# Layer one's order tables: one projection step between each two sets of 32x32 products

**Trace summary.** The page is one execution under the profiler, slowest core; times in us unless marked ns, Lnnn a source line. Parts: engine busy times, 40 slices in busy tenths (PEclk is TensorE's granted clock), DMA queues, the critical chain, the costliest instruction groups (busy, mean ns, idle before and its releaser), DMA issues.

```text
span 1762.4 us, 38758 instructions
## 1 busy us (share of the span) xinstructions
PE 1664.6 (94%) x16172; PEld 1267.4 (72%) x16172; DVE 1235.5 (70%) x2231; ACT 806.0 (46%) x1505; POOL 795.9 (45%) x713
## 2 busy tenths in 40 slices
PE   5899999999989899999999999999999999999997
PEld 5677776777776668757777777787777778777766
DVE  7578878988879788269997777535887436355553
ACT  3544444454443273365544444434767433444443
POOL 3534334344342245457883222544545545544433
PEclk9999999999999999999999999999999999999998
DMA  7212311312313123212221111123222232433312
GB/s 305 95 63 74 110 54 70 121 51 74 121 51 133 38 96 125 96 48 73 84 96 49 37 37 37 61 96 108 72 84 71 82 99 81 140 115 117 109 57 90
DMA packets 51902, 155.12 MB, mean 88 GB/s; under 512 B 5888, under 2 KB 12032, under 8 KB 51600
## 3 DMA queue, kind: packets, MB, share of 16 engines
q1 hardware_dynamic: 51728, 152.65, 25.6%
HBM read 150.50 MB, written 2.13 MB: 87 GB/s over the span
## 4 chain that ended last, share of the span: by engine, by line
PE 66%; DVE 20%; ACT 5%; issue 4%; POOL 2%; DVEq 0%; POOLq 0%; ACTq 0%
PE bank L524 16%; PE bank L528 14%; PE bank L525 14%; PE bank L1272 7%; PE bank L2360 3%; DVE ya L1599 2%; DVE best L2468 2%; DVE lru_xc L2852 2%; DVE score L2471 2%; PE bank L3077 1%; PE bank L1230 1%; PE bank L2390 1%; PE bank L3092 1%; DVE probs_t L2515 1%; PE bank L570 1%
## 5 line engine op out<-in xcount | busy, mean ns | idle before, releaser
L498 POOL TENSOR_TENSOR w_lo<-raw,w_hi 128x512 fp32r<-128x512 f32 (+2 forms) x434 | 578.6, 1349 | 603.2 <-ACT w_hi L480 591.7
L524 PE MATMUL bank<-h_hi,w_hi 128*128 128x512 f32 x1368 | 578.1, 423 | 10.2 <-ACT h_hi L973 2.5
L528 PE MATMUL bank<-h_lo,w_hi 128*128 128x512 f32 x1368 | 543.3, 397 | 10.8 <-DVE h_lo L941 6.3
L525 PE MATMUL bank<-h_hi,w_lo 128*128 128x512 f32 x1368 | 541.5, 396 | 0.0
L480 ACT ACTIVATE w_hi<-raw 128x512 fp32r<-128x512 f32 (+2 forms) x434 | 248.1, 603 | 252.7 <-PE bank L528 172.0
L524 PEld LDWEIGHTS bank<-h_hi,w_hi 128*128 128x128 f32 x1368 | 260.9, 191 | 100.2 <-issue 34.0
L528 PEld LDWEIGHTS bank<-h_lo,w_hi 128*128 128x128 f32 x1368 | 260.7, 191 | 77.1 <-DVE h_lo L941 11.4
L525 PEld LDWEIGHTS bank<-h_hi,w_lo 128*128 128x128 f32 x1368 | 261.5, 191 | 57.4 <-issue 9.3
L1599 DVE SCALAR_TENSOR_TENSOR ya<-padded,vecs,ya 128x512 f32<-128x512 f32 x240 | 214.2, 893 | 3.9
L3153 DVE CUSTOM_DVE_ANT_0 fox_probs<-bank,fox_keybias 128x128 f32<-128x128 f32 (+3 forms) x64 | 28.9, 488 | 84.7 <-PE bank L3077 84.4
L524 PE MATMUL bank<-own_hi,w_hi 128*128 128x512 f32 x208 | 82.9, 398 | 1.6 <-ACT own_hi L973 1.6
(11 more groups left out here) (412 smaller groups left out, 2826.8 us busy)
## 6 DMA issues: line engine op xcount, KB each, us to landing
raw<-even_in SPq DMA_DIRECT2D x57, 512.0 KB, 3.7
raw<-odd_in SPq DMA_DIRECT2D x39, 512.0 KB, 3.2
raw<-ada SPq DMA_DIRECT2D x32, 512.0 KB, 4.0
raw<-fox_in SPq DMA_DIRECT2D x25, 512.0 KB, 3.3
raw<-lru_in SPq DMA_DIRECT2D x24, 512.0 KB, 3.2
ada_first<-ada SPq DMA_DIRECT2D x16, 512.0 KB, 13.7
raw<-even_out SPq DMA_DIRECT2D x16, 512.0 KB, 3.3
raw<-odd_out SPq DMA_DIRECT2D x16, 512.0 KB, 3.3
```

Of the source, the lines that this page charges most:

```text
L498: e.tensor_tensor(k.w_lo[s % NSPLIT][:, at], k.raw[n % NRAW][:, at], k.w_hi[s % NSPLIT][:, at].bitcast(F32), ALU.subtract).then_inc(*did(" ...
L524: e.matmul(out, hi[:, w], x[i][0], start=start and i == 0, stop=False, skip_group_check=True)
L525: e.matmul(out, lo[:, w], x[i][0], start=False, stop=False, skip_group_check=True)
L528: m = e.matmul(out, hi[:, w], x[i][1], start=False, stop=stop and i == kt - 1, skip_group_check=True)
```

**Old kernel.**

| what | value |
|---|---|
| median of 3 runs | 1766.29 us (1761.8 to 1767.38) |
| profiled execution, its time | 1764.11 us |
| its span | 1762.4 us |
| TensorE busy | 1664.6 us, 94% of the span |
| VectorE busy | 1235.5 us, 70% |
| ScalarE busy | 806.0 us, 46% |
| GpSimd busy | 795.9 us, 45% |
| chain that ended last | TensorE 66%, VectorE 20%, ScalarE 5% |
| one tap of the convolution on VectorE (line 1599) | 893 ns mean, 240 times |
| TensorE clock granted, mean | 0.977 |

**Task.**

```python
z = h @ even_w_in[j]
a_val, a_glu, a_gate, r, k, v, wd, ad, b_gate = split_cols(z, EVEN_SIZES)
ya = conformer_conv(a_val, a_glu, conv_w[j], conv_vec[j]) * jax.nn.silu(a_gate)
yb = rwkv7_mix(r, k, v, wd, ad, ...).astype(h.dtype) * jax.nn.silu(b_gate)
out = jnp.concatenate([ya, yb], axis=-1) @ even_w_out[j]

def rwkv7_step(state, inp):
    r_t, w_t, k_t, v_t, kk_t, a_t = inp
    sa = jnp.einsum('bhvk,bhk->bhv', state, -kk_t)
    state = (state * w_t[:, :, None, :]
             + sa[..., None] * (kk_t * a_t)[:, :, None, :]
             + v_t[..., None] * k_t[:, :, None, :])
    y = jnp.einsum('bhvk,bhk->bhv', state, r_t)
    return state, y
```

**Change tried.** Only the three tables change. On TensorE `r0` to `r6` are spread one by one between `tB`, the sets and `merge0`, where before most of the sets stood back to back; `off1` and `merge1` move later or earlier by one projection step. In the last pair, which has no next pair to project, steps of the gate and of the convolution's gate (`gate4` to `gate7`, `cg00`) are spread in the same way. On VectorE `ada0` moves ahead of the first square, `ada1` ahead of `merge0`, and taps move between the adds. On ScalarE `f_square` moves ahead of `decay`, `k_copy` and `sq2` ahead of `wk0`, and `U0` ahead of `wr1`; on GpSimd `below` ahead of `wk0`. In the last pair `tB`'s copy on VectorE moves up to just behind `sq1`. No instruction is added or taken away.

```diff
 ORDER = {
     "tensor": """
         tA mm0 bonus_sum' tV k0 w_up gate0' k1 k2 k3 gate1' gate2' gate3' f_sum2 k4 k5 gate4' mm1 N gate5' gate6' k6
-        gate7' k7 Z sq1 tK tB sq2 sq2p sq3 sq3p r0 r1 sq4 r2 r3 r4 off0 r5 r6 merge0 kk_sum r7 off1 v0 v1
-        v2 v3 merge1 v4 v5 v6 v7 PAt U0 PA G C glu0 glu1 chain1 glu2 chain2 glu3 chain3 glu4 glu5 glu6 glu7 chain4
+        gate7' k7 Z sq1 tK tB r0 sq2 r1 sq2p r2 sq3 r3 sq3p r4 sq4 r5 off0 r6 merge0 kk_sum r7 v0 off1 v1
+        v2 merge1 v3 v4 v5 v6 v7 PAt U0 PA G C glu0 glu1 chain1 glu2 chain2 glu3 chain3 glu4 glu5 glu6 glu7 chain4
         val0 val1 chain5 val2 val3 val4 val5 val6 chain6 val7 U Y y""",
     "vector": """
-        mm0 val_done' tV tap0 tap25' cum tap26' tap27' powers tap28' tap29' f_norm mm1 N tap30' N_t carry tap1 tap2
-        sq1 tap3 tB tap4 sq2 sq2p k_lerp sq3p f_out tap5 sq4 ada0 tap6 turn0 tap7 tap8 merge0 tap9 ada1 turn1 tap10
-        tap11 tap12 tap13 tap14 tap15 merge1 tap16 PAt tap17 G tap18 C tap19 chain1 chain2 ada2 chain3 kk_norm tap20
+        mm0 val_done' tV tap0 tap25' cum tap26' tap27' powers tap28' tap29' f_norm mm1 N tap30' N_t carry ada0 sq1 tap1 tB tap2 sq2 tap3 sq2p k_lerp tap4 sq3p f_out tap5 sq4 turn0 ada1 merge0 turn1
+        tap6 tap7 tap8 tap9 merge1 tap10 tap11 tap12 PAt tap13 tap14 tap15 tap16 tap17 G tap18 C tap19 chain1 chain2 ada2 chain3 kk_norm tap20
         ada3 chain4 A chain5 B r_lerp chain6 R U rk v_lerp tap21 tap22 tap23 tap24 V""",
     "scalar": """
-        tA wval0' wval1' decay f_square f_log f_root powers wgate0' wgate1' before rate gate_done' N sq1 Z wk0 k_copy wk1 sq2
-        tK sq3 off0 kk_sq off1 kk_root r_copy wr0 wr1 wv0 v_copy U0 PA wv1 wglu0 V glu_done t1 wglu1""",
+        tA wval0' wval1' f_square decay f_log f_root powers wgate0' wgate1' before rate gate_done' N sq1 Z k_copy sq2 wk0
+        tK sq3 wk1 off0 kk_sq off1 kk_root r_copy wr0 U0 wr1 wv0 v_copy PA wv1 wglu0 V glu_done t1 wglu1""",
     "gpsimd": """
-        prior wgate0' inner wgate1' k_diff wk0 below wk1 r_diff wr0 wr1 wv0 wv1 v_diff wglu0 wglu1 wval0
+        prior wgate0' inner wgate1' k_diff below wk0 wk1 r_diff wr0 wr1 wv0 wv1 v_diff wglu0 wglu1 wval0
         wval1"""}
 LAST_ORDER = {
     "tensor": """
-        tA tV f_sum2 bonus_sum' gate0' mm0 mm1 N gate1' gate2' mean0 mean1 gate3' sq1 Z tK tB gate4' gate5' gate6'
-        gate7' gate0 gate1 gate2 gate3 gate4 gate5 gate6 gate7 cg00 sq2 sq2p sq3 sq3p mean2 mean3 mean4 mean5 mean6
-        sq4 cg01 cg02 cg03 cg04 cg05 off0 merge0 off1 cg06 cg07 cg10 cg11 cg12 cg13 cg14 cg15 cg16 cg17
+        tA tV bonus_sum' gate0' f_sum2 mm0 mm1 N gate1' gate2' mean0 mean1 gate3' sq1 Z tK tB gate4' gate5' gate6'
+        gate7' gate0 gate1 gate2 gate3 sq2 gate4 sq2p gate5 sq3 gate6 sq3p gate7 cg00 mean2 mean3 mean4 mean5 mean6
+        sq4 cg01 cg02 cg03 off0 cg04 cg05 merge0 cg06 off1 cg07 cg10 cg11 cg12 cg13 cg14 cg15 cg16 cg17
...
     "vector": """
-        tV ada0 mm0 mm1 N N_t val_done' tap25' ada1 ada2 ada3 f_norm tap26' tap27' tB tap28' tap29' tap30' sq1
-        f_out tap0 tap1 sq2 sq2p tap2 tap3 tap4 tap5 sq3p tap6 tap7 tap8 tap9 tap10 tap11 sq4 turn0 merge0 tap12 tap13
+        tV ada0 mm0 mm1 N N_t val_done' tap25' sq1 tB ada1 f_norm tap26' sq2 tap27' sq2p tap28' tap29'
+        tap30' sq3p f_out ada2 ada3 tap0 tap1 tap2 tap3 tap4 tap5 tap6 tap7 tap8 tap9 tap10 tap11 sq4 turn0 merge0 tap12 tap13
```

More of the change, by code:

```diff
@@ L1103 @@
         glu5 glu6 glu7 val0 val1 val2 val3 val4 val5 val6 val7 tA^ mm0^ bonus_sum tV^ k0^ w_up^ k1^ k2^ k3^ k4^ k5^
-        mm1^ N^ k6^ k7^ Z^ sq1^ tK^ tB^ sq2^ sq2p^ sq3^ sq3p^ r0^ r1^ sq4^ r2^ r3^ r4^ off0^ r5^ r6^ merge0^
-        kk_sum^ r7^ off1^ v0^ v1^ v2^ v3^ merge1^ v4^ v5^ v6^ v7^ PAt^ U0^ PA^ G^ C^ glu0^ glu1^ chain1^ glu2^
+        mm1^ N^ k6^ k7^ Z^ sq1^ tK^ tB^ r0^ sq2^ r1^ sq2p^ r2^ sq3^ r3^ sq3p^ r4^ sq4^ r5^ off0^ r6^ merge0^
+        kk_sum^ r7^ v0^ off1^ v1^ v2^ merge1^ v3^ v4^ v5^ v6^ v7^ PAt^ U0^ PA^ G^ C^ glu0^ glu1^ chain1^ glu2^
         chain2^ glu3^ chain3^ glu4^ glu5^ glu6^ glu7^ chain4^ val0^ val1^ chain5^ val2^ val3^ val4^ val5^ val6^
@@ L1109 @@
         cum powers carry k_lerp kk_norm A B r_lerp R rk v_lerp V mm0^ val_done tV^ tap0^ cum^ powers^ mm1^ N^ N_t^
-        carry^ tap1^ tap2^ sq1^ tap3^ tB^ tap4^ sq2^ sq2p^ k_lerp^ sq3p^ tap5^ sq4^ ada0^ tap6^ turn0^ tap7^ tap8^
-        merge0^ tap9^ ada1^ turn1^ tap10^ tap11^ tap12^ tap13^ tap14^ tap15^ merge1^ tap16^ PAt^ tap17^ G^ tap18^ C^
+        carry^ ada0^ sq1^ tap1^ tB^ tap2^ sq2^ tap3^ sq2p^ k_lerp^ tap4^ sq3p^ tap5^ sq4^ turn0^ ada1^
+        merge0^ turn1^ tap6^ tap7^ tap8^ tap9^ merge1^ tap10^ tap11^ tap12^ PAt^ tap13^ tap14^ tap15^ tap16^ tap17^ G^ tap18^ C^
         tap19^ chain1^ chain2^ ada2^ chain3^ kk_norm^ tap20^ ada3^ chain4^ A^ chain5^ B^ r_lerp^ chain6^ R^ U^ rk^
@@ L1115 @@
         decay wk0 powers before rate k_copy kk_sq wk1 wr0 kk_root r_copy v_copy wr1 wv0 wv1 wglu0 V glu_done wglu1 tA^
-        wval0 wval1 decay^ powers^ before^ rate^ N^ sq1^ Z^ wk0^ k_copy^ wk1^ sq2^ tK^ sq3^ off0^ kk_sq^ off1^ kk_root^
-        r_copy^ wr0^ wr1^ wv0^ v_copy^ U0^ PA^ wv1^ wglu0^ V^ glu_done^ t1^ wglu1^""",
+        wval0 wval1 decay^ powers^ before^ rate^ N^ sq1^ Z^ k_copy^ sq2^ wk0^ tK^ sq3^ wk1^ off0^ kk_sq^ off1^ kk_root^
+        r_copy^ wr0^ U0^ wr1^ wv0^ v_copy^ PA^ wv1^ wglu0^ V^ glu_done^ t1^ wglu1^""",
     "gpsimd": """
-        prior wk0 k_diff wk1 wr0 wr1 wv0 wv1 wglu0 r_diff v_diff wglu1 wval0 wval1 prior^ inner^ k_diff^ wk0^
-        below^ wk1^ r_diff^ wr0^ wr1^ wv0^ wv1^ v_diff^ wglu0^ wglu1^ wval0^ wval1^"""}
+        prior wk0 k_diff wk1 wr0 wr1 wv0 wv1 wglu0 r_diff v_diff wglu1 wval0 wval1 prior^ inner^ k_diff^ below^
+        wk0^ wk1^ r_diff^ wr0^ wr1^ wv0^ wv1^ v_diff^ wglu0^ wglu1^ wval0^ wval1^"""}
 ORDER = {
@@ L1156 @@
     "scalar": """
-        tA f_square f_log f_root wval0' wval1' N sq1 wgate0' Z tK wgate1' gate_done' gate_done sq2 sq3 off0 wgate0 wgate1
+        tA f_square f_log f_root wval0' wval1' N sq1 wgate0' Z tK wgate1' sq2 gate_done' sq3 gate_done off0 wgate0 wgate1
         wcg00 off1 cg_done0 wcg01 wcg10 wcg11 U0 PA cg_done1 cg_done2 centre0 centre1 t1 f_square^ centre2 centre3 centre4
```

**Effect.** New time over old: 1.0268, so slower.

The changed kernel took 1811.89 us (median of 4 runs, 1808.98 to 1822.31) against 1766.53 us before (4 runs): a ratio of 1.0268, 95% interval 1.0248 to 1.0288. It is slower by 2.7%; the medians lie 45 us apart.

A forecast was written before the change was run, and what follows sets the result against it. TensorE was taken to bound layer one. Saving 2.2 us per pair gives 17 us over eight pairs; with most of 3.3 us from `f_square`, 20 us, discounted to 15: 1751 us, range 1738 to 1764.

The forecast's parts named there:

- TensorE sets the pace of layer one: In layer one TensorE projects without a gap except between 32x32 sets, which idle 22.4 us, 2.8 us per pair.
- A projection step in each gap: Between the sets, steps of about 0.75 us cover a copy and a transpose; most of 2.8 us idle per pair goes.
- the slow stretch: Projection matmuls behind the third square's wait: about five at TensorE's lower clock, put at 1 us per pair.
- what it costs: Between sets and steps, six added alternations of about 0.1 us cost 0.6 us per pair; the `off0` wait about 1 us.
- Moving the output square up: Moving `f_square` up may give most of the 3.3 us that the output norm's sum waits.
- A new wait of about 1 us per pair at `off0`: TensorE waits at `off0` for the add behind `sq4`, itself behind `f_out` and a tap on VectorE; about 1 us per pair.
- The change adds no work: Across the reordered lists, the claim that the change adds no work; no size of its own.
- its sum per pair: Around the sets: 2.8 idle plus 1.0 slow clock, less 0.6 alternations and 1.0 new wait, gives 2.2 us per pair.
- The strongest way to be slower: Sets mixed with single steps keep TensorE at its lower clock, 7 us lost per pair; about 1798 us; chance slower 0.10.

**Why the prediction was wrong.**

It forecast 1751 us and the kernel took 1811.89, slower by 2.7%. The main cause is one the prediction did not look at: VectorE's new list runs five convolution taps instead of one between its copy of the product `PAt` and the additions that make `G` and the first states. TensorE waited for those states 39.1 us in seven pairs, where the whole chain of state updates waited 1.2 us before, and ran at its lower clock behind each wait, which cost 21.2 us more. With seven taps moved earlier, so that one tap stands in that place again, the changed kernel took 1757.8 us; with only the taps moved late, the kernel before took 1820.5 us.

- *TensorE sets the pace of layer one, and idles where the 32x32 sets follow each other.* Right for the kernel before. In the kernel after it idles most at another place, 40.2 us ahead of the chain against 19.3 ahead of the sets.
- *A projection step in each gap takes most of the idle time and the slow stretch away, 2.2 us per pair with what it costs.* The slow stretch went, most of the idle time did not, and the gain was mis-sized. From `sq1` to `merge0` seven pairs took 108.8 us against 118.1: 9.3 us gained, where the sum has 15.4. The granted clock there rose from 0.80 to 0.89 up to 0.96 to 1.00, but TensorE's idle time in these stretches fell only from 21.1 to 15.1 us. What went is the waiting for VectorE's transposes, 9.2 us in eight pairs. What stayed is idle time that the profile puts down to no other engine, 13.9 us before and 11.7 after, again in eight pairs. With the taps put right, TensorE's order put back to sets together took 1770.0 us instead of 1757.8; but the sets ran slower there than in the kernel before (122.2 us against 118.1), so this does not price the spreading by itself.
- *Moving the output square up gives most of the 3.3 us that the output norm's sum waits.* That wait went to 0.0, and the seven stretches from one pair's chain to the next pair's sets took 156.0 us instead of 159.6. It was not run by itself.
- *A new wait of about 1 us per pair at `off0`, behind the output add and a tap.* The place was right, the size too large: 2.0 us in the first seven pairs together, 0.53 us in the pair that was read. In the last pair it was 5.30 us, where twelve taps and two modulations stand ahead of that add. Moving it up there brought a wait of 3.68 us at a later product, and no time that could be measured.
- *"The change adds no work", and its sum per pair is made of the sets alone.* This is the step that failed. No work was added, but the taps taken out from between the sets had to go somewhere, and the list put four of them ahead of `G`. The sum had terms for VectorE's list only up to `off0`; the term from `PAt` to the chain, 5.6 us of waiting and 3.0 us more for the chain at the lower clock per pair, 60.3 us in seven, was left out. It stood in the diff: the line with `PAt tap17 G tap18 C` became `PAt tap13 tap14 tap15 tap16 tap17 G`.
- *The strongest way to be slower: the mixture of sets and single steps holds TensorE at its lower clock, 1798 us.* Near the time, but not the reason. The clock through the mixture was 1.00 in five of the seven pairs and 0.96 in two. Behind the new wait it fell to 0.51 for 4.38 us in the pair that was read.

The five taps also took twice the time that the kernel's usual ones do, which a count of taps alone would have missed: 7.63 us for five. A sum with five taps of 0.75 us, the median, would have put about 3.8 us there. The first four run while GpSimd splits weights and take 1.63 to 1.81 us each; the fifth starts after the last split has ended and takes 0.75. That the splits cause it was read from the trace and not tried by itself.

What stays partly open is why the kernel with the taps moved earlier gained only 7 us on the kernel before. Its trace shows where the rest went: seven pairs took 11.0 us less from `sq1` to `merge0` and 3.6 less from the chain to the next sets, but 9.3 us more from `merge0` to the chain (111.0 against 101.8), 3.2 of it waits left at the chain. Which of the reordered items makes the others there was not tried.

**What to carry to other kernels.**

When a list is reordered to close gaps in one stretch, follow every item that was pushed out of it to the place where it landed, and look there at which engine waits for the next item of that list. Filler work belongs ahead of a wait for the other engine, where the engine idles anyhow (34.3 us here ahead of `merge1` and `PAt`), and not just behind it, where its next result is the one that the other engine wants. The waits on TensorE were dearer than their length: 39.1 us of waiting brought 21.2 us more, because the steps behind them ran at the lower clock. And a stretch read in one pair should be summed over all of them before it is called a price: the pair read first showed the smallest loss of the seven.

**What the runs showed of the hardware.**

Taps on VectorE took about twice as long beside GpSimd's splits. The tile view of the tap's output in the kernel after, between 345 and 354 us (count, then duration ns min/median/max):

```profile
L1598 DVE SCALAR_TENSOR_TENSOR ya<-padded,vecs,ya x6: 743/1635/1807, 345.3 to 353.4; 128x512 f32<-128x512 f32 x6
```

and in the same kernel between 322 and 336 us, where GpSimd is idle for the last 8 us:

```profile
L1598 DVE SCALAR_TENSOR_TENSOR ya<-padded,vecs,ya x7: 709/752/1018, 321.7 to 335.7; 128x512 f32<-128x512 f32 x7
```

GpSimd was busy for 6.03 us of the first stretch, splitting weights. The Trainium skill says on its page "SBUF — State Buffer" (section "Who interferes with whom") that a VectorE instruction with two SBUF inputs contends with a GpSimd instruction that reads SBUF; the tap reads `padded` and `ya`, the split `raw` and `w_hi`, and the trace agrees with 1635 against 752 ns. In the whole changed kernel none of the 170 taps that ran with GpSimd idle throughout took over 753 ns; the median of the 34 that ran with GpSimd busy throughout, with splits or other work, was 1640 ns, and of the 44 such in the kernel before 1175 ns. With the taps moved ahead the mean tap in layer one was 856 ns (203.8 us for 238), against 911 in the changed kernel (216.0 us for 237).

The lower clock came behind stretches with waits, and not with the mixture as such. Sets of 32x32 products alternating with single projection steps, 14.4 to 16.6 us a pair, had a granted clock of 1.00 in five of seven pairs and 0.96 in two; the same sets mostly back to back, with waits of up to 1.73 us in the pair read, had 0.80 to 0.89 in all seven. The stop of 5.85 us was followed by 4.38 us at 0.51, which is the level of 1.2 GHz, and then 1.00 again. What in a stretch brings the clock down, the runs do not separate.
